# Bidirectional gated encoder block: four transposes moved from TensorE to DMAs through memory

## What was changed

The TensorE transposes and the copies behind them are taken out. In phase 1 SyncE stores the normalised input to a scratch tensor and reads it back with a transposing DMA straight into `hT`, where VectorE applies scale and shift in place; the backward key is stored and read back the same way. In phase 2 the forward key is read with a transposing DMA from the scratch where it lies, and the gated output goes out and back. The products of phase 2 are put in another order: both products of `m_gmlp` now stand ahead of both products of the GLA branch. The mask is kept once, not four times.

```diff
+            def xn_transpose(q):
+                e.wait_ge(d_xn, q + 1)
+                e.dma_start(out=xns[q % 2].rearrange("(k p) n -> p k n", p=128), in_=xn[:]).then_inc(st_xn, 16)
+                if q >= 2:
+                    e.wait_ge(p_k, q - 1)
+                    e.wait_ge(st_hT[q % 2], 16 * (q // 2))
+                e.wait_ge(st_xn, 16 * (q + 1))
+                e.dma_start_transpose(out=hT[q % 2][:], in_=xns[q % 2]).then_inc(ld_ht, 16)
+
+            def kb_transpose(q):
+                e.wait_ge(d_kb, q + 1)
+                e.dma_start(out=qks[st1(q)[1]][:, KB * D:], in_=qk[:, KB, :]).then_inc(st_kb, 16)
+                if q >= 1:
+                    e.wait_ge(p_kv, n_kv(q - 1))
...
+                e.wait_ge(st_kb, 16 * (q + 1))
+                e.dma_start_transpose(out=ktok[0][:], in_=qks[st1(q)[1]][:, KB * D:]).then_inc(ld_kt, 16)
...
                     g = st1(q)[1]
+                    kb_transpose(q)
                     if q % PER:
                         sb_store(q, 0)
                     e.wait_ge(d_kf, q + 1)
-                    e.dma_start(out=qks[g], in_=flat(qk)).then_inc(st_qk, 16)
+                    e.dma_start(out=qks[g][:, 0:KB * D], in_=qk[:, 0:KB, :].rearrange("p k n -> p (k n)")
+                                ).then_inc(st_qk, 16)
+                if s + 1 < NST:
+                    xn_transpose(s + 1)
                 if s + 2 < NST:
-                    e.wait_ge(d_xn, s + 2)
                     x_load(s + 2)
...
+        def load_kt(e, s):
+            if s >= 1:
+                e.wait_ge(r_kv, n_kv(s - 1))
+            e.dma_start_transpose(out=ktok[1][:], in_=qks[s][:, KF * D:(KF + 1) * D]).then_inc(ld_k2, 16)
...
                         load_sb(e, s + 1)
+                        load_kt(e, s + 1)
+                    for k in range(2):
+                        e.wait_ge(v_og, 2 * s + k + 1)
+                        e.dma_start(out=ogs[s % 2][k * 128:(k + 1) * 128, :], in_=og[k]).then_inc(st_og, 16)
+                    if s >= 1:
+                        e.wait_ge(r_bg, 2 * s)
+                    e.wait_ge(st_og, 32 * (s + 1))
+                    e.dma_start_transpose(out=ogT, in_=ogs[s % 2]).then_inc(ld_og, 16)
...
-                if q >= 0:
-                    pe_kt(e, q)
...
                 if q >= 0:
-                    e.wait_ge(a_kt, q + 1)
+                    e.wait_ge(ld_kt, 16 * (q + 1))
+                    e.wait_ge(d_sp, 2 * q + 2)
                     e.wait_ge(a_v, 2 * q + 2)
                     pe_kv(e, q, 1)
...
-                    if s + 1 < NST:
-                        trans_h(s + 1)
...
-                    if s + 1 < NST:
-                        e.wait_ge(d_h, s + 2)
                     e.wait_ge(d_vsn, 2 * s + 2)
...
-                    e.wait_ge(v_og, 2 * s + 2)
-                    for k in range(2):
-                        for kc in range(8):
-                            ins = e.transpose(out=PB[b][:, kc * ST + k * 128:kc * ST + (k + 1) * 128],
-                                              in_=og[k][:, kc * 128:(kc + 1) * 128], identity=ident[:])
-                    ins.then_inc(r_ot, 1)
...
                     fm(c, Wu, h, 0).then_inc(r_mm, 1)
+                    e.wait_ge(v_og, 2 * s + 2)
+                    fm(b, Wu, h, 512).then_inc(r_mm, 1)
...
-                    e.wait_ge(b_ot, s + 1)
+                    e.wait_ge(ld_og, 16 * (s + 1))
                     fm(a, Wzm, ogT, 0).then_inc(r_bg, 1)
                     e.wait_ge(b_ml, 2 * s + 2)
-                    fm(d, Wu, h, 512).then_inc(r_mm, 1)
-                    e.wait_ge(b_mm, 2 * s + 1)
-                    fm(c, Wzm, ogT, 512).then_inc(r_bg, 1)
+                    fm(d, Wzm, ogT, 512).then_inc(r_bg, 1)
...
             def h_evac(q):
                 seq = st1(q)[0]
-                e.wait_ge(p_h, q + 1)
...
+                e.wait_ge(ld_ht, 16 * (q + 1))
                 for kc in range(8):
-                    ins = e.tensor_scalar(out=hT[q % 2][:, kc, :], in0=PB[d][:, kc * ST:(kc + 1) * ST],
+                    ins = e.tensor_scalar(out=hT[q % 2][:, kc, :], in0=hT[q % 2][:, kc, :],
```

More of the change, by code:

```diff
@@ L69, in build_program @@
     sbs = nc.dram_tensor("s_sb", [2 * NST, 128, D], BF16, kind="Internal").ap()
+    xns = nc.dram_tensor("s_xn", [2, ST, D], BF16, kind="Internal").ap()
+    ogs = nc.dram_tensor("s_og", [2, ST, D], BF16, kind="Internal").ap()
     wst = nc.dram_tensor("s_wst", [7, 128, 8 * D], BF16, kind="Internal").ap()
@@ L106, in build_program @@
         ident = sb(top, "ident", [128, 128], BF16)
-        mskb = sb(top, "mskb", [128, 512], I32)
+        mskb = sb(top, "mskb", [128, 128], I32)
         egf = sb(top, "egf", [128, NST, 16], F32)
@@ L145, in build_program @@
         qk = sb(top, "qk", [128, 4, D], BF16)
-        ktok = sb(top, "ktok", [128, 2, 512], BF16)
+        ktok = sb(top, "ktok", [128, 8, 128], BF16, 2)
         T = sb(top, "T", [128, D], F32)
@@ L155, in build_program @@
         zero = sb(top, "zero", [128, 1], F32)
-        warm = sb(top, "warm", [128, NST], F32)
+        warm = sb(top, "warm", [128, NST], BF16)
         stage = flat(Wst).bitcast(F32).rearrange("p (k n) -> p k n", n=D)
@@ L172, in build_program @@
         ws32 = T[:].rearrange("p (a b) -> p a b", a=8)
-        msk32 = flat(ktok).bitcast(F32)
+        msk32 = flat(ktok[0]).bitcast(F32)
         ones32 = Sb[0][:].bitcast(F32)[:, 0:128]
[L176 to L179, removed]
+        (p_ra, p_vs, p_zf, p_zb, p_kv, p_u, p_v, p_zm, p_sg, p_q, p_k, p_gt) = sems(
+            "p_", "ra vs zf zb kv u v zm sg q k gt")
+        (a_ss, a_vs, a_ex, a_ln, a_s, a_u, a_lr, a_E, a_eg, a_zm, a_v) = sems(
+            "a_", "ss vs ex ln s u lr E eg zm v")
         (d_ra, d_kb, d_kf, d_q, d_bn, d_xn, d_T, d_Ts, d_sc, d_vsn, d_h, d_sp, d_sg, d_gz, d_gt) = sems(
@@ L182, in build_program @@
         g_init, g_fold = sems("g_", "init fold")
+        st_kb, st_xn, ld_kt, ld_ht, st_og, ld_og, ld_k2 = sems("", "st_kb st_xn ld_kt ld_ht st_og ld_og ld_k2")
         st_qk, st_pr, st_gt, ld_bg, ld_gB, st_w = sems("", "st_qk st_pr st_gt ld_bg ld_gB st_w")
@@ L221, in build_program @@
         ssx = sb(top, "ssx", [128, 2], F32)
-        (r_at, r_kt, r_zg, r_kv, r_o, r_wo, r_ml, r_ot, r_mm, r_bg, r_bm) = sems(
-            "r_", "at kt zg kv o wo ml ot mm bg bm")
-        (b_A, b_kt, b_zg, b_s, b_ro, b_x, b_ml, b_ot, b_mm, b_rx) = sems("b_", "A kt zg s ro x ml ot mm rx")
+        (r_at, r_zg, r_kv, r_o, r_wo, r_ml, r_mm, r_bg, r_bm) = sems(
+            "r_", "at zg kv o wo ml mm bg bm")
+        (b_A, b_zg, b_s, b_ro, b_x, b_ml, b_mm, b_rx) = sems("b_", "A zg s ro x ml mm rx")
         (v_cp, v_T, v_Ts, v_wo, v_og, v_bg, v_bm, v_mrg, v_fin) = sems("v_", "cp T Ts wo og bg bm mrg fin")
@@ L253, in load_qk @@
             e.wait_ge(st_qk, 16 * (q_of(s) + 1))
+            e.wait_ge(st_kb, 16 * (q_of(s) + 1))
             if s >= 1:
@@ L317, in gate_load @@
                             ).then_inc(ld_ga[kc % 3], 16)
+            def xn_transpose(q):
[11 more added lines that the diff above has]
+                    e.wait_ge(p_kv, n_kv(q - 1))
+                else:
+                    e.wait_ge(m_msk, 17)
+                e.wait_ge(st_kb, 16 * (q + 1))
+                e.dma_start_transpose(out=ktok[0][:], in_=qks[st1(q)[1]][:, KB * D:]).then_inc(ld_kt, 16)
             def ht_store(q):
@@ L324, in w_load @@
                 e.dma_start(out=flat(slot), in_=wst[w]).then_inc(ld_w2[k], 16)
-            e.wait_ge(d_xn, 1)
+            xn_transpose(0)
             x_load(1)
@@ L370, in sp_phase1 @@
                     load_sb(e, 0)
+                    e.wait_ge(st_qk, 16 * (q_of(0) + 1))
+                    load_kt(e, 0)
                 if s < NST:
@@ L387, in sp_phase2 @@
             load_pr(e, 0)
-            e.wait_ge(p_h, NST)
+            e.wait_ge(st_xn, 16 * NST)
             e.dma_start(out=fg[:], in_=fin_g[0:1, :].broadcast_to([128, D])).then_inc(ld_fg, 16)
@@ L502, in pe_rowsum @@
             ins.then_inc(b_rs, 1)
-        def pe_kt(e, q):
-            e.wait_ge(d_kb, q + 1)
-            e.wait_ge(d_sp, 2 * q + 2)
-            for k in range(2):
[L508 to L511, removed]
         def pe_kv(e, q, k):
             for h4 in range(4):
-                ins = e.matmul(P[c][:, h4 * 256:(h4 + 1) * 256], lhsT=ktok[:, k, h4 * 128:(h4 + 1) * 128],
+                ins = e.matmul(P[c][:, h4 * 256:(h4 + 1) * 256], lhsT=ktok[0][:, 2 * h4 + k, :],
                                rhs=vb[q % 2][:, k, h4 * 256:(h4 + 1) * 256], start=True, stop=True)
@@ L539, in z @@
                 return ins
-            def trans_h(q):
-                e.wait_ge(d_xn, q + 1)
-                for k in range(2):
-                    for kc in range(8):
-                        ins = e.transpose(out=PB[d][:, kc * ST + k * 128:kc * ST + (k + 1) * 128],
-                                          in_=xn[:, k, kc * 128:(kc + 1) * 128], identity=ident[:])
-                ins.then_inc(p_h, 1)
```

(60 more changed lines are left out.)

## What the kernel has to compute

```python
h = _rmsnorm(x, norm_g) * (1.0 + scale[:, None, :]) + shift[:, None, :]
p = h @ w_in                      # q, k, v, z_gla, ra_f, ra_b, u, vs, z_gmlp, m_gla, m_gmlp
...
o = o_fw + o_bw                   # chunked gated linear attention, forward and backward
o = o * lax.rsqrt(jnp.mean(o * o, axis=-1, keepdims=True) + EPS) * gla_norm_g[None, :, None, :]
y_gla = (o * jax.nn.silu(z_gla)) @ w_br_gla
...
y_gmlp = (u * sg * jax.nn.silu(z_gmlp)) @ w_br_gmlp
merged = jax.nn.sigmoid(m_gla) * y_gla + jax.nn.sigmoid(m_gmlp) * y_gmlp
return x + gate[:, None, :] * (merged @ w_out)   # then a final RMSNorm
```

## The kernel as it stood

| | |
|---|---|
| median of 3 runs | 1662.76 us (1659.22 to 1664.39) |
| profiled execution | 1659.43 us |
| its span, slowest core | 1657.9 us (cores: 1643.7 to 1657.9) |
| TensorE busy | 1490.8 us (90%) |
| VectorE busy | 937.8 us (57%; mostly 88% in the slices of phase 1) |
| ScalarE busy | 811.6 us (49%) |
| chain that ended last | TensorE 69%, VectorE 14%, DMA 7%, ScalarE 4% |
| HBM traffic | 165.28 MB read, 81.27 MB written |
| DMA queue of SyncE's transfers | 179.52 MB, 30.5% of 16 engines' span |

### Profiler output for the unedited kernel

One profiled execution on the slowest core, in us unless ns is written; L12 is line 12 of the kernel. 1 busy time (PEld: TensorE's weight loads), 2 busy tenths in 40 slices (PEclk: granted clock), 3 DMA queues, 4 the chain that ended last, 5 costly groups with the idle time before them and its releaser, 6 DMA issues.

```text
span 1657.9 us, 29823 instructions; the slowest of 8 cores (1643.7 to 1657.9 us)
## 1 busy us (share of the span) xinstructions
PE 1490.8 (90%) x11492; PEld 1082.4 (65%) x11492; DVE 937.8 (57%) x1345; ACT 811.6 (49%) x1197; POOL 100.5 (6%) x97
## 2 busy tenths in 40 slices
PE   5759859998988889899957999999999999999997
PEld 0336527666656666677746777777777778777775
DVE  1235818888888888788842445444334543444443
ACT  1325516665655565666633454444545444455542
POOL 1000000121122222000000000000000000000000
PEclk9879979999999999999988999999999999999999
DMA  9993845863343443222693233222235332323311
GB/s 268 186 157 77 193 121 107 190 216 133 145 159 128 141 158 116 86 109 94 219 306 124 90 128 128 102 104 91 82 128 178 128 123 82 110 86 111 122 51 52
DMA packets 64429, 220.74 MB, mean 133 GB/s; under 512 B 10070, under 2 KB 10070, under 8 KB 58270
## 3 DMA queue, kind: packets, MB, share of 16 engines
q1 hardware_dynamic: 45856, 179.52, 30.5%
q0 software_dynamic: 18432, 39.30, 12.7%
HBM read 165.28 MB, written 81.27 MB: 149 GB/s over the span
## 4 chain that ended last, share of the span: by engine, by line
PE 69%; DVE 14%; DMA 7%; issue 4%; ACT 4%; another core or an unknown queue 1%; DVEq 0%; SPq 0%; ACTq 0%; POOL 0%; POOLq 0%
PE ps L660 27%; PE ps L653 13%; PE ps L530 12%; PE ps L523 9%; DMA W<-w_ada 3%; DMA W<-w_in 2%; DVE hT L1118 2%; DVE Cf L1080 1%; DVE tmm L1257 1%; DVE xn L1107 1%; DVE Cb L1080 1%; PE ps L552 1%; DVE T L1233 1%; DVE vsn L1188 1%
## 5 line engine op out<-in xcount | busy, mean ns | idle before, releaser
L530 PE MATMUL ps<-hT,W 128*128 128x256 bf16 x3072 | 363.8, 280 | 20.6 <-DMA W<-w_in 17.6
L530 PEld LDWEIGHTS ps<-hT,W 128*128 128x128 bf16 x3072 | 306.8, 100 | 71.2 <-issue 22.2
L523 PE MATMUL ps<-W,hT 128*128 128x512 bf16 x1024 | 239.6, 388 | 24.4 <-DVE T L1066 11.0
L660 PE MATMUL ps<-hT,W 128*128 128x256 bf16 x2048 | 231.4, 273 | 2.2 <-DVE wsT L1249 2.2
L660 PEld LDWEIGHTS ps<-hT,W 128*128 128x128 bf16 x2048 | 199.6, 98 | 28.7 <-issue 2.6
L523 PEld LDWEIGHTS ps<-W,hT 128*128 128x128 bf16 x1024 | 99.5, 100 | 144.6 <-issue 43.3
L1288 DVE SCALAR_TENSOR_TENSOR qk<-qk,ps 128x1024 f32<-128x1024 f32 x32 | 39.1, 1221 | 266.1 <-PE ps L660 266.1
L844 ACT ACTIVATE vb<-ps 128x1024 bf16<-128x1024 f32 x32 | 32.7, 1023 | 189.5 <-PE ps L523 189.4
L653 PE MATMUL ps<-W,vb 128*128 128x512 bf16 x512 | 117.0, 382 | 6.0 <-DVE T L1233 3.1
L653 PE MATMUL ps<-W,hT 128*128 128x512 bf16 x512 | 115.7, 379 | 3.1 <-DVE tmm L1257 3.1
L660 PE MATMUL ps<-Cf,W 128*128 128x256 bf16 x1024 | 117.0, 273 | 0.0
(11 more groups left out here) (164 smaller groups left out, 2291.5 us busy)
## 6 DMA issues: line engine op xcount, KB each, us to landing
xt<-x SPq DMA_DIRECT2D x48, 512.0 KB, 6.9
s_qk<-qk SPq DMA_DIRECT2D x16, 1024.0 KB, 4.3
gu<-s_qk SPq DMA_DIRECT2D x16, 1024.0 KB, 4.9
W<-s_wst SPq DMA_DIRECT2D x7, 2048.0 KB, 9.9
W<-w_in POOLq DMA_DIRECT2D x5, 2048.0 KB, 52.9
W<-w_ada SPq DMA_DIRECT2D x8, 1024.0 KB, 16.9
s_hts<-hT SPq DMA_DIRECT2D x16, 512.0 KB, 2.8
s_v<-vb SPq DMA_DIRECT2D x16, 512.0 KB, 2.6
```

The lines of the kernel that those rows point to most:

```text
L523: ins = e.matmul(P[pr][:, H[n]], lhsT=h[:, kc, k * 128:(k + 1) * 128], rhs=W[:, kc, H[n]], start=(kc == 0), stop=(kc == 7))
L530: ins = e.matmul(P[pr][:, m * ST:(m + 1) * ST], lhsT=W[:, kc, c0 + m * 128:c0 + (m + 1) * 128], rhs=h[:, kc, :], start=(kc == 0), stop=(kc ...
L660: ins = e.matmul(P[pr][:, m * ST:(m + 1) * ST], lhsT=W[:, kc, c0 + m * 128:c0 + (m + 1) * 128], rhs=h[:, kc, :], start=(kc == 0), stop=(kc ...
```

## A guess before measuring

The prediction took TensorE, at 90% of the span, to bound the kernel. It summed 1663 - 45 (transposes) - 25 (vanished wait) + 20 (late landings and switch of phases) to about 1613 us, range 1575 to 1725.

## Measured

Slower: a run takes 4.2% more time than it did.

The changed kernel takes 1730.0 us (median of 4 runs, 1727.38 to 1736.69) where the kernel before takes 1662.12 (4 runs): ratio 1.0416, 95% interval 1.0381 to 1.0450, so 68 us slower.

A forecast was written before the change was run, and what follows sets the result against it.

The forecast's parts named there:

- the input has 8 to 9 us before VectorE wants it: Phase 1: slack for the normalised input's store and transposing load, 8 to 9 us before VectorE needs it.
- 2.8 us store: Price taken for landing a 512 KB store in memory: 2.8 us, read from the profile.
- a load taken as 5: Transposing load of 512 KB, assumed about 5 us because no profile row priced it; somewhat less for 256 KB.
- The 20 us allowed for late landings and the switch of phases: Cost added to the sum for late-landing loads and the change from phase 1 to phase 2: 20 us.
- 24 transposes per tile, 45 us in all: Both phases: each of 32 tile passes drops 24 TensorE transposes, about 1.5 us each pass, about 45 us saved.
- 25 us from the vanished wait for VectorE's move out of PSUM: Phase 1: TensorE's 4.93 us wait for VectorE's move goes; 1.5 us counted there, about 25 us saved.
- The gated output's slack of 9.5 us: Phase 2: gated output complete at 1228.50, needed at 1238; 9.5 us for store and load, just enough.
- The backward key, forecast about 1 us late per tile: Phase 1: key ready at 586.10, used at 593.79; 7.7 us for its round trip, maybe 1 us late per tile.
- The other side: 512 KB transposing loads need 10 us or more; TensorE waits about 4 us per tile, about 1720 us; slower 0.35.

## Looking back

### Why the prediction was wrong

The forecast was 1613 us, in a range of 1575 to 1725, with 60% for faster; measured were 1730.0, slower by 4.2%.

The main cause: in phase 1 the normalised input now travels to memory and back before VectorE can scale it, and beside GpSimd's 2 MB weight copies that takes over 20 us where about 7 were free. Sent through memory alone in the old kernel, with a plain load, the input cost 56.4 us (1716.51 against 1660.13); put back on TensorE, with the other three transposes still going through memory by plain loads, the kernel took 1653.72 us where with all four by plain loads it took 1707.33. Moving the copies to later tiles moved the lost time with them: the step from tile 3 to 4 fell from 54.9 to 40.7 us, and that from tile 10 to 11 grew from 50.6 to 58.1.

- Step that failed: "the input has 8 to 9 us before VectorE wants it", held against a 2.8 us store and a load taken as 5. I read the store's price from a median over all tiles of another store. The input's store lands in 3 to 4 us in quiet tiles (12 to 14, without GpSimd work) but in 10 to 15 in tiles 0 to 4, and the load behind it took 17.8 us in tile 3. The 20 us allowed for late landings and the switch of phases became 72 in phase 1 and 15 at the switch.
- "24 transposes per tile, 45 us in all" (32 times its 1.5 us is 48): right in phase 2, where a tile went from 48.2 to 46.9 us and the phase gained 20 us; worth nothing in phase 1, where quiet tiles take 40.8 us before and 40.7 after. TensorE is busy 1.3 us less in such a tile and waits about 2 us for ScalarE's silu instead (30.6 us in 15 tiles). TensorE's high busy share there had hidden that another chain, over ScalarE and VectorE, takes just as long: in the changed kernel's quiet tile the chain that ended last leaves TensorE for 24 of the 41 us.
- "25 us from the vanished wait for VectorE's move out of PSUM": none in net, for the same reason. The wait did vanish (34.0 us in 13 tiles; the 4.93 us read was the longest of them, a quiet tile had 0.66), but in its place stand those for silu and 15.1 us for VectorE's normalised vs. The move itself fell only from 401 to 341 ns per instruction when it read SBUF. And VectorE was busy 83% from tile 4 to tile 15, not 88: an 8 on the page is a slice of 80% or more.
- The gated output's slack of 9.5 us was enough, as forecast: store and transposing load land before use and TensorE never waits for them.
- The backward key, forecast about 1 us late per tile, made TensorE wait 30.7 us, but 21.2 of them once, at the switch of phases, where its store was issued behind phase 2's weight loads and took 18 us. Without the input's round trip the switch still lost 13.5 us; with the input alone through memory it lost 1.2: the loss there goes with the other trips, and TensorE's long wait there is for the key.
- The other side was named as transposing loads of 10 us or more that hurt both phases, 1720 us. That its time is close is luck, the mechanism is mostly another one: phase 2 gained, and with plain loads in place of the transposing ones the kernel still took 1707.33 us. The transposing as such is 23 of the 68 us: the input's load lands in 7.6 us in place of 4.9 (medians; 10 to 18 in tiles 3, 5, 8, 9 and 10 of phase 1), and its issue holds SyncE 3.7 us in place of 0.3. Of the 23 us some 13 lie in tiles 5 to 11, where the plain round trip costs nothing; why the load is slow there stays open. Loads in 256-byte pieces, as many packets as the transposing loads have, gave 1713.44, so the packets are not it.

In the terms of the forecast's sum, by the stretches of the profiled executions: the 45 us for the transposes became 20, the 25 for the wait nothing, and the 20 for late landings 72 + 15; with 2 us at the start, 1662 - 20 + 72 + 15 + 2 gives 1731. By whole kernels the input's trip is 53.6 us (with the other three trips) or 56.4 us (alone), two measurements that agree, and the transposing 22.7 us.

### What to carry to other kernels

Before work is moved from a busy engine to a trip through memory, find the tiles in which other transfers are in flight and price store plus load there, not by a median: the slack must hold in the worst tile, since an engine that works in order passes the wait on, and here moving the scaling later brought back at most a third of the loss. Test first whether a tile without that work would be shorter at all: a busy engine (TensorE at 98% of a quiet tile) beside another chain of the same length gives nothing back. Here the gated output and the forward key stood that test in phase 2, the input did not.

### What the runs showed of the hardware

- A transposing load occupies the issuing queue for long: 1.22 to 1.32 us for the backward key's 256 KB, 1.34 to 18.01 us for 512 KB of the input, against 0.32 us for a plain load of either kind.
- A 512 KB store that lands in 2.8 to 3.6 us in quiet tiles takes 12.7 to 16.9 us beside a 2 MB copy from memory to memory (copies in tiles 10 to 13, and in tiles 1 to 4, of the kernels with plain loads).
- A 512 KB transposing load lands in 4.5 to 4.9 us in tiles 12 and 13, but in 4.5 to 15.0 us in tiles 5 to 11, where a plain load of the same bytes takes 3.5 to 7.0 us; pieces of 256 B as such, with a plain load, cost nothing clear of noise.
- Waits of TensorE cost more than their length: after 11.36 us idle a run of 16 matmuls took 5.98 us, after 15.54 us 4.73, where 3.62 is usual. The granted clock was 0.50 (1.2 GHz) right after the wait and 0.88 over the hard tile, in place of 1.00.
